# Running the first two projection tiles among the arriving token tiles, and the RG-LRU gate matmuls one projection later

### What is the reference?

```python
hn = rmsnorm(x, norm1)
proj = hn @ w_in                   # 24 tiles of 128 features, and 8 gate columns b_raw, a_raw
xr, yr, qkv_raw, z, rest = split(proj)
xc = causal_conv(xr) + conv_b      # RG-LRU branch, 4 steps of 128 features
gate_r = sigmoid(xc @ w_a + b_a)   # block-diagonal, the "RG-LRU gate matmuls"
gate_i = sigmoid(xc @ w_i + b_i)
log_a = -8 * gate_r * softplus(-lam)
a = exp(log_a)
h = scan(a, sqrt(1 - a * a) * gate_i * xc)
out_rg = gelu(yr) * h
qkv = silu(causal_conv(qkv_raw)); ...   # then gated delta rule, output projection, SwiGLU FFN
```

### Which lines change?

The token tiles get three load buffers instead of two, and their transposes use two PSUM banks (6 and 7) instead of four. The weights of the first two feature tiles are loaded ahead of later token tiles, and these two tiles are projected group by group, each group as soon as its tokens are there. The projection of the gate columns comes after that. In each RG-LRU step, TensorE now projects tile 2j+1 (in the first step it is done already) and tile 2j+2, and only then runs the gate matmuls of step j. The order of the SyncE queue in the RG-LRU steps stays as it was.

```diff
+    XS = 3
-    xin = [B(f"xin{s}", [P, D]) for s in range(2)]
+    xin = [B(f"xin{s}", [P, D]) for s in range(XS)]
...
         # SyncE
-            for m in range(2, MT):
-                eng.wait_ge(xn_done, m - 1)
...
+            load_x(1)
+            load_x(2)
+            load_first_w(0)
+            for m in range(XS, MT):
+                eng.wait_ge(xn_done, m - XS + 1)
+                load_x(m)
+                if m == XS:
+                    load_first_w(1)
+                if m == 5:
+                    eng.dma_start(gw_raw[:, :, :], i["w_gates"]).then_inc(gw_in, 16)
...
         # TensorE
+            def first_tiles(n, s):
+                a, m = GROUPS[n]
+                eng.wait_ge(xt_free, 2 * -(-(a + m) // P))
+                eng.wait_ge(w_hi_done, s + 1)
+                eng.wait_ge(w_lo_done, s + 1)
+                for f in range(KT):
+                    mm = mm3(eng, bank(s, n)[:, 0:m], w_hi[s][:, f, :], w_lo[s][:, f, :],
+                             ht_hi[:, f, a:a + m], ht_lo[:, f, a:a + m], f == 0, f == KT - 1)
+                mm.then_inc(proj, 1)
...
-            for m in range(MT):
-                eng.wait_ge(xn_done, m + 1)
-                eng.wait_ge(xt_free[m % 2], m // 2)
-                transposes(m % 2, P if m < NC else TS)
-                if m in (4, 7):
-                    gates((m - 4) // 3)
-            gates(2)
+            for m in range(4):
+                transposes(m)
+            first_tiles(0, 0)
+            transposes(4)
+            first_tiles(0, 1)
+            transposes(5)
+            transposes(6)
+            first_tiles(1, 0)
+            transposes(7)
+            first_tiles(1, 1)
+            transposes(8)
             for s in range(2):
-                eng.wait_ge(xt_free[s], NC // 2 + 1 - s)
+                first_tiles(2, s)
+            for n in range(3):
+                gates(n)
...
+            turn_gates()
+
             def rg_tile(j):
-                project(2 * j, 0)
-                if isinstance(j, int) and j == 0:
-                    turn_gates()
-                project(2 * j + 1, 1)
+                if not (isinstance(j, int) and j == 0):
+                    project(2 * j + 1, 1)
+                project(2 * j + 2, 0)
...
-            loop(eng, PAIRS, two_tiles(TQ))
-            loop(eng, H // 2, two_tiles(TZ))
+            def two_tiles(j):
+                for s in range(2):
+                    project(TQ + 2 * j + s + 1, 1 - s)
+
+            loop(eng, PAIRS + H // 2 - 1, two_tiles)
+            project(TZ + H - 1, 1)
...
         # VectorE, step j
                 conv(rb_xc[:, 0:WC], rb_x, lambda q: rg_par[:, q, one], rg_par[:, 4, one], rg_conv, 4 * j)
-                split_w(2 * j + 2, 0)
-                split_w(2 * j + 3, 1)
+                if not (isinstance(j, int) and j == 0):
+                    split_w(2 * j + 2, 0)
+                    split_w(2 * j + 3, 1)
```

More of the change, by code:

```diff
@@ L175, in input_block @@
     S = nc.alloc_semaphore
-    const_in, more_in, x_in = S("const_in"), S("more_in"), [S(f"x_in{s}") for s in range(2)]
+    const_in, more_in, x_in = S("const_in"), S("more_in"), [S(f"x_in{s}") for s in range(XS)]
     ssq, root, xn_done = S("in_ssq"), S("in_root"), S("xn_done")
-    xt_done, ht_hi_done, xt_free = S("xt_done"), S("ht_hi_done"), [S(f"xt_free{s}") for s in range(2)]
+    xt_done, ht_hi_done, xt_free = S("xt_done"), S("ht_hi_done"), S("xt_free")
     gw_in, gw_hi_done, gw_lo_done = S("gw_in"), S("gw_hi_done"), S("gw_lo_done")
-    gate_proj, gate_tok = S("gate_proj"), S("gate_tok")
+    gate_proj, gate_tok, gate_out = S("gate_proj"), S("gate_tok"), S("gate_out")
     graw_done, sp_arg, exp_done = S("graw_done"), S("sp_arg"), S("exp_done")
@@ L215, in _, with load_x, load_first_w @@
         def _(eng):
-            eng.dma_start(xin[0][:, :], i["x"][0:P, :]).then_inc(x_in[0], 16)
+            def load_x(m):
+                n = P if m < NC else TS
+                eng.dma_start(xin[m % XS][0:n, :], i["x"][m * P:m * P + n, :]).then_inc(x_in[m % XS], 16)
+            def load_first_w(s):
+                eng.dma_start(w_raw[s][:, :, :], i["w_in"][s]).then_inc(w_in[s], 16)
+            load_x(0)
             for dst, src in first_consts:
                 eng.dma_start(dst, src).then_inc(const_in, 16)
-            eng.dma_start(xin[1][:, :], i["x"][P:2 * P, :]).then_inc(x_in[1], 16)
-            eng.dma_start(gw_raw[:, :, :], i["w_gates"]).then_inc(gw_in, 16)
-            for m in range(2, MT):
-                eng.wait_ge(xn_done, m - 1)
[L223 to L227, removed]
+            load_x(1)
[8 more added lines that the diff above has]
+                    eng.dma_start(gw_raw[:, :, :], i["w_gates"]).then_inc(gw_in, 16)
             for dst, src in more_consts:
@@ L290, in _, with transposes @@
             eng.wait_ge(const_in, NFIRST)
-            def transposes(s, n):
+            def transposes(m):
+                n = P if m < NC else TS
+                eng.wait_ge(xn_done, m + 1)
                 for half in range(2):
+                    if m:
+                        eng.wait_ge(xt_free, 2 * (m - 1) + half + 1)
                     for kk in range(4):
                         f = 4 * half + kk
-                        mm = eng.transpose(bank(s, half)[:, kk * P:kk * P + n],
-                                           xn[s][0:n, f * P:(f + 1) * P], ident[0:n, 0:n])
+                        mm = eng.transpose(psum[6 + half][:, kk * P:kk * P + n],
+                                           xn[m % 2][0:n, f * P:(f + 1) * P], ident[0:n, 0:n])
@@ L300, in gates @@
             def gates(n):
                 a, m = GROUPS[n]
-                tiles = -(-(a + m) // P)
-                eng.wait_ge(xt_free[0], (tiles + 1) // 2)
-                eng.wait_ge(xt_free[1], tiles // 2)
                 eng.wait_ge(gw_hi_done, 1)
                 eng.wait_ge(gw_lo_done, 1)
+                if n == 2:
+                    eng.wait_ge(gate_out, 1)
                 for f in range(KT):
-                    mm = mm3(eng, psum[5 + n][0:2 * H, 0:m], gw_hi[:, f, :], gw_lo[:, f, :],
+                    mm = mm3(eng, psum[6 + n % 2][0:2 * H, 0:m], gw_hi[:, f, :], gw_lo[:, f, :],
@@ L321, in _ @@
+            transposes(4)
[6 more added lines that the diff above has]
+            transposes(8)
             for s in range(2):
-                eng.wait_ge(xt_free[s], NC // 2 + 1 - s)
+                first_tiles(2, s)
+            for n in range(3):
+                gates(n)
             def turn_gates():
-                eng.wait_ge(evac_done, 1)
+                eng.wait_ge(evac_done, 3)
@@ L381, in _, with square @@
+            project(TZ + H - 1, 1)
         @block.scalar
         def _(eng):
[L383 to L389, removed]
+            def square(m):
+                n = P if m < NC else TS
+                if m > 1:
+                    eng.wait_ge(xt_done, 2 * (m - 1))
+                eng.wait_ge(x_in[m % XS], 16 * (m // XS + 1))
+                eng.activation(xn[m % 2][0:n, :], xin[m % XS][0:n, :], ACT.Square, scale=D ** -0.5,
+                               accum_out=in_stat[0:n, m % 2, 0:1]).then_inc(ssq, 1)
@@ L390, in high @@
+            def high(m):
+                n = P if m < NC else TS
                 for half in range(2):
                     eng.wait_ge(xt_done, 2 * m + half + 1)
-                    eng.activation(ht_hi[:, 4 * half:4 * half + 4, toks],
-                                   bank(s, half)[:, :].rearrange("p (f t) -> p f t", t=P)[:, :, 0:n],
+                    eng.activation(ht_hi[:, 4 * half:4 * half + 4, m * P:m * P + n],
+                                   psum[6 + half][:, :].rearrange("p (f t) -> p f t", t=P)[:, :, 0:n],
@@ L394, in high @@
                                    ACT.Copy).then_inc(ht_hi_done, 1)
[L396 to L422, removed]
             def split_next(t, s, load):
@@ L427, in split_next, with rg_rows @@
                 eng.activation(w_hi[s][:, :, :], w_raw[s][:, :, :], ACT.Copy).then_inc(w_hi_done, 1)
-            eng.wait_ge(rg_init, 1)
-            eng.wait_ge(g_done, 2)
-            def rg_tile(j):
+            square(0)
+            for m in range(1, MT):
+                square(m)
+                high(m - 1)
+                if m in (2, 4):
+                    split_next(m // 2 - 1, m // 2 - 1, 1)
+                if m == 7:
+                    eng.wait_ge(gw_in, 16)
+                    eng.activation(gw_hi[:, :, :], gw_raw[:, :, :], ACT.Copy).then_inc(gw_hi_done, 1)
+            high(NC)
+            def rg_rows(j):
+                first = isinstance(j, int) and j == 0
                 eng.wait_ge(rg_conv, 4 * j)
@@ L436, in rg_tile @@
                     e = min(a + m, SEQ)
-                    eng.wait_ge(proj, 6 * j + n + 1)
+                    eng.wait_ge(proj, 2 * n + 1 if first else 6 * j + n + 1)
                     eng.activation(rb_x[:, HIST + a:HIST + e], bank(0, n)[:, 0:e - a], ACT.Copy)
@@ L445, in rg_tile @@
```

(49 more changed lines are left out.)

### Where does the old version spend its time?

One profiled execution on the slowest core, in us unless ns is written; L12 is line 12 of the kernel. 1 busy time (PEld: TensorE's weight loads), 2 busy tenths in 40 slices (PEclk: granted clock), 3 DMA queues, 4 the chain that ended last, 5 costly groups with the idle time before them and its releaser, 6 DMA issues.

```text
span 1610.6 us, 23009 instructions
## 1 busy us (share of the span) xinstructions
PE 1533.3 (95%) x9003; PEld 1398.8 (87%) x9003; DVE 716.2 (44%) x1132; ACT 351.4 (22%) x569; POOL 132.0 (8%) x200
## 2 busy tenths in 40 slices
PE   5999999998999999998899999999999999999997
PEld 3799899997888888886598999989898989989896
DVE  5356544534566666565333333342424333332415
ACT  5354533231111111111120211112020211111012
POOL 1000000001222222211000000000000000000001
PEclk7999999997999999999899999999999999999999
DMA  5012122162122211122170201111010102010002
GB/s 195 14 43 85 53 105 91 66 209 79 40 66 65 65 59 40 64 72 72 63 277 27 75 25 57 32 46 52 26 52 26 52 26 78 26 52 26 0 0 111
DMA packets 52561, 105.12 MB, mean 65 GB/s; under 512 B 4784, under 2 KB 30320, under 8 KB 52528
## 3 DMA queue, kind: packets, MB, share of 16 engines
q1 hardware_dynamic: 52528, 104.67, 18.8%
HBM read 82.66 MB, written 22.00 MB: 65 GB/s over the span
## 4 chain that ended last, share of the span: by engine, by line
PE 45%; issue 2%; ACT 1%; DVE 1%; DMA 1%; POOL 0%; DVEq 0%; ACTq 0%; POOLq 0%
PE bank L86 15%; PE bank L88 15%; PE bank L87 15%; ACT gu_hi L1592 1%; DMA out_y<-y_out 1%; DVE acc L1678 0%; DVE y_out L1642 0%; DVE hf L1654 0%; ACT y_out L1628 0%; POOL fstat L1693 0%; DVEq L1677 0%; ACTq L75 0%; POOL fstat L1691 0%; POOLq L1510 0%; DVE gu_lo L1635 0%
## 5 line engine op out<-in xcount | busy, mean ns | idle before, releaser
L86 PE MATMUL bank<-ht_hi,w_hi 128*128 128x364 f32 (+1 forms) x576 | 190.4, 330 | 0.0
L88 PE MATMUL bank<-ht_hi,w_lo 128*128 128x364 f32 (+1 forms) x576 | 189.4, 329 | 0.0
L87 PE MATMUL bank<-ht_lo,w_hi 128*128 128x364 f32 (+1 forms) x576 | 189.4, 329 | 0.0
L1654 DVE TENSOR_TENSOR hf<-sg,bank 128x364 f32<-128x364 f32 (+1 forms) x66 | 35.1, 532 | 342.9 <-PE bank L88 340.8
L86 PE MATMUL bank<-ht_hi,gu_first_hi 128*128 128x364 f32 (+1 forms) x528 | 173.4, 328 | 1.4 <-PEq L842 1.4
L87 PE MATMUL bank<-ht_lo,gu_first_hi 128*128 128x364 f32 (+1 forms) x528 | 173.3, 328 | 0.0
L88 PE MATMUL bank<-ht_hi,gu_lo 128*128 128x364 f32 (+1 forms) x528 | 173.2, 328 | 0.0
L86 PE MATMUL bank<-ht_hi,gu_hi 128*128 128x364 f32 (+1 forms) x528 | 173.1, 328 | 0.0
L87 PE MATMUL bank<-ht_lo,gu_hi 128*128 128x364 f32 (+1 forms) x528 | 173.1, 328 | 0.0
L88 PE MATMUL bank<-ht_hi,gu_first_lo 128*128 128x364 f32 (+1 forms) x528 | 173.0, 328 | 0.0
L1678 DVE TENSOR_TENSOR acc<-acc,bank 128x512 f32<-128x512 f32 (+1 forms) x198 | 132.3, 685 | 90.3 <-PE bank L88 90.3
(11 more groups left out here) (267 smaller groups left out, 2458.6 us busy)
## 6 DMA issues: line engine op xcount, KB each, us to landing
w_raw<-in_w_in SPq DMA_DIRECT2D x24, 512.0 KB, 4.2
dn_raw<-in_w_down SPq DMA_DIRECT2D x22, 512.0 KB, 4.3
scratch_qkv<-cb_y SPq DMA_DIRECT2D x12, 512.0 KB, 2.7
qkv_in<-scratch_qkv SPq DMA_DIRECT2D x8, 768.0 KB, 6.3
gu_first_raw<-in_w_gate SPq DMA_DIRECT2D x11, 512.0 KB, 3.5
gu_first_raw<-in_w_up SPq DMA_DIRECT2D x11, 512.0 KB, 4.3
gu_raw<-in_w_gate SPq DMA_DIRECT2D x11, 512.0 KB, 3.5
gu_raw<-in_w_up SPq DMA_DIRECT2D x11, 512.0 KB, 4.3
```

The source lines that it names most:

```text
L86: pe.matmul(out, w_hi, x_hi, start=start, stop=False)
L87: pe.matmul(out, w_hi, x_lo, start=False, stop=False)
L88: return pe.matmul(out, w_lo, x_hi, start=False, stop=stop)
L1654: eng.tensor_tensor(hf[b][:, 0:m], sg[b][:, 0:m], psum[2 * b + 1][:, 0:m], ALU.mult).then_inc(hf_done, 1)
```

### How long did it take before?

| what | value |
|---|---|
| median of 3 runs | 1613.39 us (1612.88 to 1613.64) |
| span of the profiled execution | 1610.6 us |
| TensorE busy | 1533.3 us, 95% of the span |
| VectorE, ScalarE busy | 716.2 us, 351.4 us |
| projection of tile 0, 72 matmuls | from 48.44 to 60.53 us |
| last tanh of the four RG-LRU steps starts | 79.94, 108.96, 138.47, 167.99 us |

### Faster or slower?

New time over old: 1.0273, so slower.

The changed kernel takes 1656.08 us, median of four runs (1655.1 to 1657.96), against 1613.14 us for the kernel before, here also of four runs. The ratio is 1.0273, with a 95% interval of 1.0259 to 1.0288. The span of its profiled execution is 1653.3 us, 42.7 us longer than the 1610.6 us before.

A forecast was written before the change was run, and what follows sets the result against it. TensorE was taken to bound the kernel; 33 + 13 us of new idle time less 8 us gained made 38 us, and 6 us of slow clock made 44: 1613.4 + 44 = 1657 us, range 1640 to 1668 us.

The forecast's parts named there:

- The idle time: RG-LRU steps: TensorE stands still 11.1 us in three steps, 33 us, and some 13 us more after the fourth gates.
- The reason given for it: SyncE queue, RG-LRU steps: weights of 2j+4 load only after step j's store, which waits for VectorE's last product; 23.2 us.
- The token stage: Input stage: projections of the first two tiles fill most of 10 us of TensorE's waits for tokens; 8 us gained.
- The clock: Projections after the four idle stretches: each should begin at the slow clock, 1.5 us each, 6 us together.
- The other side: RG-LRU steps: weights of 2j+4 in place when reached, no 46 us of idle time, about 1605 us; chance of faster 0.04.

### Why was the prediction right, and where its chain was not?

**The outcome.** The forecast was 1657 us (1640 to 1668), slower; 1656.08 us were measured. The main cause: with the RG-LRU gate matmuls moved behind projection 2j+2, one projection (12 us) instead of two covers the some 23 us from a step's gates to the split weights of tile 2j+4. TensorE stops for 11.3, 11.9 and 11.8 us in the first three steps, one projection after the gates, and for 10.6 us after the fourth gates, 45.5 us together. With TensorE's old order put back and everything else of the change kept, the time was 1616.5 us and no such stop over 1.1 us was left.

**The idle time, 33 + 13 us forecast.** Measured 34.9 + 10.6 = 45.5 us against 46: the sum held. It was worked out from the time between a step's gates and the finished low half, and this length hardly changed (23.16 us before, 23.05 after, in the first step). The two parts of the sum missed in opposite directions, so that 45.5 against 46 is partly luck. The three stops took 34.9 us, not 33, as the chain is longer in the second and third step (23.8 and 23.6 us; 23.65 us in both before). The fourth took 10.6 us, not 13, as the projection behind the decay matmuls takes 13.6 us and not 12.1: eleven of its matmuls start 0.30 us apart, in the kernel before as well.

**The reason given for it failed.** The prediction said that the weights come late because their load stands behind the step's store in the SyncE queue, and that with the weights in place the idle time would not arise. With the loads moved ahead of the store, the weights' high half was ready 12.5 us earlier, yet the time only fell from 1656.1 to 1652.4 us. Two waits end within about a microsecond of each other (0.74, 1.20 and 1.00 us in the three steps). The second is VectorE's program order: the low half of the weights is made after the step's products and after the next step's convolution, and that ends at 105.13 us where the low half starts at 105.88. Only with both out of the way, the load ahead of the store and the low half ahead of the scan and convolution, did the three stops shrink to 1.6 us and the time to 1616.5 us. The row to see it by was there before the change: the same low half had waited only 0.86 us for ScalarE's high half, so its engine had become free just ahead of it.

That the load was held back is true, but was not enough. The Trainium skill, "DMA: Bandwidth & Descriptors", section "Anatomy of one DMA — SWDGE (gpsimd) path", says that a DMA's semaphore wait is served by the sequencer that issues it, ahead of the engines that move data. The traces here agree, for SyncE: in the changed kernel the load goes out at 101.09, behind a store that VectorE released at 99.7; put ahead of that store, the data were there before ScalarE came to it at 92.24.

**The token stage, 8 us gained forecast.** Tiles 0 and 1 with the gate columns and their turned copy were done at 67.34 us against 73.27 before, 5.9 us gained. The term was too large: the two banks for the transposes brought a wait of their own, 6.1 us, in place of the 10 us for tokens, so the waits fell by 3.9 us only; the other 2.0 us of the gain are not taken apart here. Left out of the sum was a second gain: the waits of 2.0 us ahead of the first gates and of 3.6 us inside the later ones went away, 5.6 us. Together 11.5 us, not 8. But by itself, without the new order of the RG-LRU steps, the new token stage is worth nothing: with the old order back, TensorE waited 12.0 us for the first convolution, and the kernel was 0.25% slower than before (0.15 to 0.34%).

**The clock, 6 us forecast.** The forecast had 1.5 us for each stop, without a working. After the four stops 10, 18, 12 and 10 matmuls started 0.303 us apart instead of 0.166: 50 x 0.137 = 6.9 us. The sum by measured terms is 45.5 + 6.9 - 11.5 = 40.9 us of the 42.7 us by which the span grew. The rest lies between the terms: counted from the start of one matmul to the start of the next, the stops are 46.2 us, the four projections behind them 7.6 us longer together than undisturbed ones of 11.9 us, and the gains 5.8 + 5.3 = 11.1 us, which gives 42.7 us. So the forecast total came this close in part by luck: the gain left out and the clock's larger cost partly cancel.

**The other side failed as well.** With the weights in place the prediction had no new idle time and about 1605 us; with the weights of the first three stops there early, 42 of the 45.5 us stayed. Even the kernel with the first three stops gone took 1616.5 us, since the fourth, 11.7 us there, has a chain of its own. In the changed kernel its rows are:

```profile
226.35 0.36 SPq L252 DMA_DIRECT2D scratch_rg<-rb_gy  x1
229.00 0.81 SPq L244 DMA_DIRECT2D w_raw<-in_w_in  x2
229.13 1.15 ACT L518 ACTIVATE cb_x<-bank 128x364 f32<-128x364 f32 x3 [10.22 <-issue]
231.28 4.20 DVE L645 SCALAR_TENSOR_TENSOR cb_y<-cb_x,conv_w,cb_y 128x1112 f32<-128x1112 f32 x3
232.49 1.06 ACT L429 ACTIVATE w_hi<-w_raw 128x1024 fp32r<-128x1024 f32 x1 [2.09 <-DMA w_raw<-in_w_in]
235.39 1.22 DVE L572 TENSOR_TENSOR w_lo<-w_raw,w_hi 128x1024 fp32r<-128x1024 f32 x1
236.71 0.64 PE L86 MATMUL bank<-ht_hi,w_hi 128*128 128x364 f32 x1 [10.58 <-DVE w_lo L572]
```

The last step's store holds back both the load of the weights and ScalarE's copy of the next tile (`cb_x`). The load is not what ends last: the high half is done at 233.55, and the low half still waits until 235.39 for VectorE's convolution of that copy, its program order again. This chain was read from the trace and not tested, and no run shows the time of the new order with all four stops gone.

### What carries over to other kernels?

Before the order of work on one engine is changed, count how much ready work is left to cover each chain that the engine later waits for: here one projection of 12 us took the place of two against a chain of 23 us. When a wait names one releaser, look at how long the waiting engine had been free: if it was about a microsecond or less, its own program order stands right behind the releaser, and removing the one without the other returns only that microsecond (here 3.7 us in three steps, and 39.6 us with both removed). Filling a gap upstream pays only if the next thing downstream can also start earlier.

### What did the runs show of the hardware?

The cost of a stop to TensorE's clock is not the same each time. After stops of 11.3, 11.9, 11.8 and 10.6 us the engine began at the lower of its two levels (1.2 of 2.4 GHz) and stayed there for 3.2, 5.6, 3.8 and 3.2 us. The view by stretches of the changed kernel gives the length of the stretch, the busy us of TensorE and of its weight loads, then those of VectorE, ScalarE and GpSimd; the granted clock is third from the end, 1.00 for the higher level:

```profile
107.20:112.00 4.80, 4.80 (x20) 4.80 (x21) 1.23 (x1) 2.16 (x5) 0.00 (x0) 0.67 0.02 3
149.10:157.00 7.90, 7.88 (x32) 7.90 (x33) 1.23 (x1) 2.17 (x5) 0.00 (x0) 0.64 0.00 0
191.90:199.50 7.60, 7.52 (x35) 7.55 (x36) 1.22 (x1) 2.22 (x6) 0.00 (x0) 0.75 0.00 0
236.70:244.00 7.30, 7.29 (x35) 7.30 (x36) 6.00 (x5) 3.13 (x8) 1.71 (x3) 0.77 0.17 72
```

The second stop, hardly longer than the third, cost 18 slow matmuls against 12. The Trainium skill, "TensorE: Matmul & The Clock Gate", section "What's actually happening", states that the number of slow matmuls at a kernel's start differs from run to run. The four restarts in this one trace vary likewise, with 10 to 18; starts of one kernel in several runs were not compared.

A long stop is not needed for a slow start. Behind the gates and small decay matmuls of the fourth step, with only 0.75 us of idle time just ahead of the decay matmuls, eleven matmuls of the next projection started 0.30 us apart, in the kernel before (from 170.11 us) and in the changed one (from 212.81 us). In the kernel with the loads and the low half made early none did, after the same 0.75 us.
